# A decoder step on one core: the convolution's layer norm in two halves of the tokens

## The chip, the core and the metric

The kernel runs on one core of a Trainium2 chip. The metric is the device time of one execution in microseconds (us), the median of several runs; lower is better. All data is f32 except where said. TensorE (PE) multiplies matrices into PSUM, VectorE (DVE) and ScalarE (ACT) work on SBUF and PSUM, GpSimd (POOL) does some elementwise work and indirect DMAs, and SyncE (SP) issues most DMAs. Each engine runs its own instructions in the order written and waits on semaphores.

## The reference, cut to what matters

The program is one step of a two-layer decoder for 512 prompt tokens and 8 x 4 = 32 sampled tokens, 544 in all, of width 1024. Layer 0 is a convolution module and a mixture of experts (MoE), layer 1 differential attention and another MoE. The change lies in the layer norm inside the convolution module:

```
def layernorm(x, g, b):
    xf = x.astype(jnp.float32)
    mu = jnp.mean(xf, axis=-1, keepdims=True)
    xc = xf - mu
    y = xc * lax.rsqrt(jnp.mean(xc * xc, axis=-1, keepdims=True) + EPS)
    return (y * g + b)

def conv_module(xn, past, w_pw1, b_pw1, w_dw, b_dw, ln_g, ln_b, w_pw2, b_pw2):
    u = xn @ w_pw1 + b_pw1
    glu = u[..., :D_MODEL] * jax.nn.sigmoid(u[..., D_MODEL:])
    ...
    h = jax.nn.silu(layernorm(conv, ln_g, ln_b))
    return h @ w_pw2 + b_pw2, full[:, -(CONV_WIDTH - 1):]
```

The mean and the mean square are over the 1024 channels, for each token by itself.

## The kernel before, in words

In the convolution module the channels lie on the partitions: `cv` holds the convolution's result as KD = 8 tiles of 128 channels, each with NTOK = 544 tokens along the free dimension. A mean over channels is therefore a matmul: the weights `C("mean")` are a 128x128 matrix of 1/1024, and the eight tiles are accumulated into PSUM, so that every partition of the result holds the mean of each token. 544 f32 values do not fit one PSUM bank, so the helper `all_tokens` (L1115) issues two matmuls for a tile, one for each half of HTOK = 272 tokens, into two neighbouring banks; each f32 matmul shows as two rows in the trace.

There is no planner: the order on each engine is the order in which its block is written, and the blocks meet through semaphores. The stage, by engine:

- PE (block at L1635): the first pointwise product, then for tiles 4 to 7 the depthwise convolution as matmuls (`conv_product`, L1648), and `mean(m)` (L1660): tiles 0 to 2 in between, tiles 3 to 7 at the end (L1704), into banks 6 and 7, then one signal `mean`. Then for each tile the mean of its squares (`sq`, L1709), into banks 0 and 1, and one signal `var`. Then `pw2_rows` (L1069), the second pointwise product: eight products of 128 tokens by 512 columns, of which the first four (tokens 0 to 255) are taken tile by tile as `conv_h` tells that the tile is there, and the other four whole; then the sampled tokens.
- DVE: the taps of tiles 0 to 3, the sampled tokens' convolution, then from L1869 on: wait for `mean`, eight subtractions of 128x544 (L1872), wait for `var`, add the epsilon (L1874), wait for the root, reciprocal (L1876), eight scalings (L1879). Behind that it adds the product's rows to the residual (`row_added`, L1091).
- ACT: squares of the eight tiles (L1774), the root (L1776), Silu with gain and bias of the eight tiles into `xT` (L1779). The root and Silu need different function tables, and a table load stands ahead of each; the load waits for nothing but ACT's own order.
- SP and POOL: SP has by then issued the second product's weights (L1493) and the first experts' (L1521); POOL has added a bias to the residual (L1585). Neither waits for anything in the layer norm.

Behind the product come the router (transposes L1021 and logits L1129), and the MoE of layer 0 (L1150 to L1178), then attention and the second MoE. The next weights that SP loads (L1521, slots 2 and 3) wait for the product's end.

Of the kernel before, what the change touches and what calls it, by code (L numbers as in the profile page):

```python
# [47 lines left out]
EPS = 1e-6  # L48
# [67 lines left out]
def program(nc, a, o, scratch):  # L116

    with ExitStack() as ctx:
        def sb(name, shape, dt=F32):
# [15 lines left out]


        IN_ORDER = {
            "pe_conv": (("state_t", 2 * KD), ("pw1_mm", KD), ("last_t", 2), ("mean", 1), ("var", 1)),
            "dve_ln": (("centred", KD), ("var_eps", 1), ("scaled", KD)),
            "act_conv": (("sig", KD), ("last_rows", 4), ("sq", KD), ("ln_sd", 1), ("conv_h", KD)),  # L140
            "pe_qkv": (("k_mm", NH), ("v_mm", N_ROWS), ("k_back", 2 * NT), ("q_mm", NH)),
            "dve_qkv": (("lam_sum", 1), ("v_done", N_ROWS), ("q_dve", NH)),
            "act_qkv": (("kT", NH), ("k_rows", 2 * NT), ("q_act", NH), ("lam_exp", 1)),
# [56 lines left out]
        def C(name):  # L200
            s, w = CCOL[name]
            return con[:, s:s + w]
# [866 lines left out]
        def pw2_rows(pe):  # L1069

            w = [RG((c + 2) * SLOT, 4096).rearrange("p (k n) -> p k n", k=KD) for c in range(2)]

            def product(n, k):
                i, c = n // 2, n % 2
                mm = pe.matmul(ps[PW2_BANKS[n % 4]], xT[:, k, 128 * i:128 * i + 128], w[c][:, k, :], start=(k == 0), stop=(k == KD - 1))  # L1075
                if k == KD - 1:
                    mm.then_inc(sem("pw2_mm"), 1)

            for k in range(KD):
                pe.wait_ge(sem("conv_h"), at("conv_h", k + 1))  # L1080
                for n in range(4):
                    product(n, k)
            for n in range(4, 8):
                if n - 3 > 0:
                    pe.wait_ge(sem("pw2_add"), at("pw2_add", n - 3))
                for k in range(KD):
                    product(n, k)
            pe.wait_ge(sem("pw2_add"), at("pw2_add", 5))
            sampled_rows(pe, ps[PW2_BANKS[0]], xTd, w).then_inc(sem("pw2_mm"), 1)
# [545 lines left out]
        @block.tensor  # L1635
        def _(pe):
            pe.wait_ge(sem("con_in"), at("con_in", 16))
            turn_pe(pe, "mix0", xhat, NT)

            def state_turned(k):  # L1640

                for b in range(2):
                    if k > 0:
                        pe.wait_ge(sem(f"past{b}"), at(f"past{b}", k))
                    pe.transpose(ps[6 + b][:, 0:120], state[0:120, b, 128 * k:128 * k + 128], ident[0:120, 0:120]).then_inc(sem("state_t"), 1)
            wait_turned(pe, "mix0")

            def conv_product(n):  # L1648

                m = PE_CONV[n]  # L1650
                pe.wait_ge(sem(f"shifted{n % 3}"), at(f"shifted{n % 3}", 64 * (n // 3 + 1)))
                pe.wait_ge(sem("tapw"), at("tapw", n + 1))
                for q in range(TAPQ):
                    rows = 128 if q < TAPQ - 1 else 32 * (CONVW % 4)
                    for b in range(4):
                        mm = pe.matmul(ps[PE_CONV_BANK[n]][32 * b:32 * b + 32, :], tapw[0:rows, n % 3, b, q, :], shifted[0:rows, n % 3, b, 4 * q:4 * q + SEQ],  # L1656
                                       start=(q == 0), stop=(q == TAPQ - 1), tile_position=(0, 32 * b))
                mm.then_inc(sem("pe_taps"), 1)

            def mean(m):  # L1660
                if m in PE_CONV:
                    pe.wait_ge(sem("conv_pe"), at("conv_pe", PE_CONV.index(m) + 1))
                else:
                    pe.wait_ge(sem("conv"), at("conv", m + 1))
                pe.wait_ge(sem("conv_s"), at("conv_s", m + 1))
                return all_tokens(pe, 6, C("mean"), cv, m)

            for m in range(KD):
                c = m // 2
                if m % 2 == 0:  # L1670
                    pe.wait_ge(sem(f"w_pw1_{c}"), at(f"w_pw1_{c}", 32))
                if m - 1 > 0:
                    pe.wait_ge(sem("glu"), at("glu", m - 1))
                if m == 1:

                    pe.wait_ge(sem("past0"), at("past0", KD))
                    pe.wait_ge(sem("past1"), at("past1", KD))
                w = RG(c * SLOT, 4096).rearrange("p (k b n) -> p k b n", k=KD, b=2)
# [24 lines left out]

            for m in range(3, KD):  # L1704
                mm = mean(m)
            mm.then_inc(sem("mean"), 1)
            for m in range(KD):
                pe.wait_ge(sem("sq"), at("sq", m + 1))
                mm = all_tokens(pe, 0, C("mean"), sq, m)  # L1709
            mm.then_inc(sem("var"), 1)  # L1710

            for c in range(2):
                pe.wait_ge(sem(f"w_pw2_{c}"), at(f"w_pw2_{c}", 16))
            pw2_rows(pe)
            for l in LAYERS:
                moe_pe(pe, l)
                if l == 0:
                    attention_pe(pe)

        @block.scalar  # L1720
        def _(act):
# [47 lines left out]
                act.copy(last_p[0:32, 512 * half:512 * half + 512], ps[LAST_BANKS[0]][0:32, :]).then_inc(sem("last_rows"), 1)  # L1769
                act.copy(last_s[0:32, 512 * half:512 * half + 512], ps[LAST_BANKS[1]][0:32, :]).then_inc(sem("last_rows"), 1)  # L1770
            conv_tile(3)
            for m in range(KD):
                act.wait_ge(sem("centred"), at("centred", m + 1))
                act.activation(sq[:, m, :], cv[:, m, :], ACT.Square).then_inc(sem("sq"), 1)  # L1774
            act.wait_ge(sem("var_eps"), at("var_eps", 1))
            act.activation(lnr, lnr, ACT.Sqrt).then_inc(sem("ln_sd"), 1)  # L1776
            for m in range(KD):
                act.wait_ge(sem("scaled"), at("scaled", m + 1))
                act.activation(xT[:, m, :], cv[:, m, :], ACT.Silu, bias=P("ln_b")[:, m:m + 1], scale=P("ln_g")[:, m:m + 1]).then_inc(sem("conv_h"), 1)  # L1779
            for i in range(NT):  # L1780
                act.wait_ge(sem("pw2_add"), at("pw2_add", min(2 * (i + 1), N_ROWS)))
                row_squares(act, "ffn0", i)
# [15 lines left out]
        def _(v):  # L1798
# [67 lines left out]
            glu(KD - 1)  # L1866
            for m in PE_CONV:
                conv_sampled(m)
            v.wait_ge(sem("mean"), at("mean", 1))  # L1869
            v.wait_ge(sem("conv_s"), at("conv_s", KD))  # L1870
            for m in range(KD):
                v.tensor_tensor(halves(cv[:, m, :]), halves(cv[:, m, :]), two_banks(6), ALU.subtract).then_inc(sem("centred"), 1)  # L1872
            v.wait_ge(sem("var"), at("var", 1))
            v.tensor_scalar(halves(lnr), two_banks(0), EPS, None, ALU.add).then_inc(sem("var_eps"), 1)  # L1874
            v.wait_ge(sem("ln_sd"), at("ln_sd", 1))
            link(v, v.reciprocal(lnr, lnr))  # L1876
            v.wait_ge(sem("centred"), at("centred", KD))
            for m in range(KD):
                v.tensor_tensor(cv[:, m, :], cv[:, m, :], lnr, ALU.mult).then_inc(sem("scaled"), 1)  # L1879
            v.wait_ge(sem("bias_added"), at("bias_added", NT))  # L1880

            v.wait_ge(sem("conv_h"), at("conv_h", KD))
# [66 lines left out]
```

## Time and profile before

| what | value |
|---|---|
| median of 3 runs | 1401.61 us (1400.88 to 1401.88) |
| the profiled execution, own time | 1404.37 us |
| its span, first to last instruction | 1402.5 us |
| PE busy | 1225.8 us, 87% of the span |
| DVE, ACT, POOL busy | 475.7, 281.3, 129.3 us |
| mean granted clock of PE | 0.937 |

A row of the timeline gives the start in us from the span's start, the duration, the engine, the line, what is written and read, and in brackets the idle time before it with what ended it. The chain of waits is the sequence of work that ended last, followed back from the end. The granted clock is the share of TensorE's full speed that the throttle allowed: 1.00 or 0.50. Lines L... are those of the kernel before, unless the text says otherwise; the change moves later lines by 1 to some 16.

### The profile page before, as it was taken

How to read it: one execution, taken by the hardware profiler on the slowest of the kernel's cores; microseconds unless marked ns; L12 is line 12 of the kernel's file. 1: busy time of each engine (PE TensorE's matmuls, PEld its weight loads, DVE VectorE, ACT ScalarE, POOL GpSimd, SP SyncE). 2: the span in 40 equal slices, each digit the busy share in tenths (PEclk: the TensorE clock that was granted, in tenths of full speed). 3: DMA queues.
4: the chain of work that ended last, by engine and by line, in shares of the span. 5: the costliest groups of instructions: out<-in, count | busy, mean ns of one | idle time of the engine just before them, and what ended most of it. 6: DMA issues, size and time to landing. Idle time of an engine off the chain costs nothing.

```text
span 1402.5 us, 16279 instructions
## 1 busy us (share of the span) xinstructions
PE 1225.8 (87%) x6066; PEld 750.1 (53%) x6066; DVE 475.7 (34%) x1087; ACT 281.3 (20%) x728; POOL 129.3 (9%) x107
## 2 busy tenths in 40 slices
PE   5999979989999936999989998787899789999970
PEld 4888444734444415854767776555634634444430
DVE  3799541231122125001017765312203412112115
ACT  4024341100111113000115665111210200111112
POOL 0101500031000020000011110000000031000003
PEclk9999999879999977999999999888999699999995
DMA  9504550604999975001214445787676716999915
GB/s 317 205 15 105 168 179 0 238 13 147 366 370 369 317 263 207 0 15 48 80 55 154 137 122 178 285 324 288 202 271 225 258 46 217 374 370 368 350 60 206
DMA packets 139656, 277.47 MB, mean 198 GB/s; under 512 B 7415, under 2 KB 85432, under 8 KB 139558
## 3 DMA queue, kind: packets, MB, share of 16 engines
q1 hardware_dynamic: 126518, 231.77, 48.2%
q0 software_dynamic: 8160, 26.78, 5.3%
q10 hardware_dynamic: 4896, 17.83, 3.1%
q8 instruction: 52, 0.85, 0.2%
q14 instruction: 30, 0.25, 0.0%
HBM read 241.81 MB, written 35.41 MB: 198 GB/s over the span
## 4 chain that ended last, share of the span: by engine, by line
PE 78%; DVE 6%; DMA 6%; issue 4%; ACT 2%; POOL 2%; SPq 2%; POOLq 0%; ACTq 0%; DVEq 0%
PE banks L1118 18%; PE banks L1160 16%; PE banks L1178 8%; PE banks L1075 4%; PE banks L368 4%; PE banks L448 4%; PE banks L456 4%; PE banks L555 4%; DMA work<-in_cache_k 2%; PE banks L1150 2%; PE banks L1656 2%; PE banks L1129 2%; PE banks L1021 2%; PE banks L520 2%; POOL owner L1600 1%
## 5 line engine op out<-in xcount | busy, mean ns | idle before, releaser
L1160 PE MATMUL banks<-ring,work 128*128 128x512 f32 x512 | 226.9, 596 | 5.9 <-DVE work L1389 5.9
L1118 PE MATMUL banks<-xT,ring 128*128 128x272 f32 x768 | 179.6, 394 | 0.8 <-DVE xT L1044 0.8
L1160 PEld LDWEIGHTS banks<-ring,work 128*128 128x128 f32 x512 | 97.6, 191 | 128.3 <-issue 128.3
L1118 PEld LDWEIGHTS banks<-xT,ring 128*128 128x128 f32 x768 | 145.3, 191 | 30.5 <-DVE xT L1044 1.0
L1389 DVE TENSOR_TENSOR work<-banks,par 128x512 f32<-128x512 f32 x64 | 41.2, 686 | 255.5 <-PE banks L1150 255.5
L1178 PE MATMUL banks<-ring,work 128*128 128x512 f32 x256 | 115.6, 594 | 2.0 <-ACT work L1246 2.0
L448 PE MATMUL banks<-con,work 128*128 128x128 f32 x512 | 76.0, 296 | 32.4 <-DMA work<-in_cache_k 30.4
L1834 DVE SCALAR_TENSOR_TENSOR xhat<-work,par,xhat 128x512 f32<-128x512 f32 x120 | 91.1, 809 | 1.6
L448 PEld LDWEIGHTS banks<-con,work 128*128 128x128 f32 x512 | 60.3, 151 | 58.5 <-DMA work<-in_cache_k 34.3
L456 PE MATMUL banks<-ring 128*64 128x128 f32 x1024 | 73.8, 290 | 0.0
L1178 PEld LDWEIGHTS banks<-ring,work 128*128 128x128 f32 x256 | 46.1, 190 | 48.8 <-issue 45.9
L836 DVE COPY ring<-banks 128x512 f32<-128x512 f32 x64 | 44.2, 691 | 80.6 <-PE banks L448 80.4
L1240 ACT ACTIVATE work<-banks 128x256 f32<-128x256 f32 x32 | 12.3, 385 | 278.2 <-PE banks L1160 278.2
L456 PEld LDWEIGHTS banks<-ring 128*64 128x64 f32 x1024 | 58.2, 143 | 11.3 <-issue 9.6
L655 ACT COPY ring<-banks 128x512 f32<-128x512 f32 x64 | 37.5, 586 | 133.3 <-PE banks L448 133.2
L1075 PE MATMUL banks<-ring,xT 128*128 128x512 f32 x128 | 56.7, 605 | 6.8 <-ACT xT L1779 6.8
L1113 PE MATMUL banks<-con 128*128 128x512 f32 x132 | 62.3, 633 | 0.0
L1118 PE MATMUL banks<-work,ring 128*128 128x272 f32 x256 | 58.8, 392 | 0.0
L1600 POOL DMA_INDIRECT owner<-ids,slot_i x20 | 19.2, 959 | 429.1 <-DVE slot_i L1372 423.7
L555 PE MATMUL banks<-ring,work 128*128 128x512 f32 x128 | 56.9, 598 | 0.0
L967 ACT ACTIVATE junk<-resid 128x1024 f32<-128x1024 f32 (+1 forms) x25 | 26.4, 1056 | 148.3 <-DVE resid L1096 95.3
L1610 POOL DMA_INDIRECT work<-rows,tokrow x32 | 30.2, 942 | 277.2 <-PE banks L1150 273.4
(256 smaller groups left out, 1359.2 us busy)
## 6 DMA issues: line engine op xcount, KB each, us to landing
ring<-in_moe_w_gate SPq DMA_DIRECT2D x34, 1024.0 KB, 8.4
ring<-in_moe_w_up SPq DMA_DIRECT2D x34, 1024.0 KB, 11.0
ring<-in_moe_w_down SPq DMA_DIRECT2D x34, 1024.0 KB, 13.2
work<-in_cache_k SPq DMA_DIRECT2D x64, 512.0 KB, 3.8
ring<-in_cache_v SPq DMA_DIRECT2D x64, 512.0 KB, 5.3
y_rows<-work ACTq DMA_DIRECT2D x34, 512.0 KB, 6.9
ring<-in_conv_w_pw SPq DMA_DIRECT2D x8, 1024.0 KB, 13.4
ring<-in_w_kv SPq DMA_DIRECT2D x4, 2048.0 KB, 10.1
```

The lines of the kernel that those rows point to most:

```text
L368: mm = pe.matmul(ps[n % 4][0:ROWS[i], :], xT[:, k, 128 * i:128 * i + ROWS[i]], w[:, k, :], start=(k == 0), stop=(k == KD - 1))
L448: mm = pe.transpose(ps[b][:, 128 * h:128 * h + 128], kring[:, g % 4, c0:c0 + 128], ident)
L456: mm = pe.matmul(ps[4 + p // 4][64 * j:64 * j + 64, c0:c0 + 128], qdec[:, 2 * pair + j, h, :], kp[n % 2][j][:, h, :], start=(h == 0), stop ...
L555: mm = pe.matmul(ps[WO_BANKS[n % 4]], oT[:, k, 128 * i:128 * i + 128], wo[c][:, k, :], start=(k == 0), stop=(k == KD - 1))
L836: v.tensor_copy(kp[n % 2][j][:, 0:4, :], ps[0][:, :].rearrange("p (h n) -> p h n", h=4)).then_inc(sem("kp0"), 1)
L1075: mm = pe.matmul(ps[PW2_BANKS[n % 4]], xT[:, k, 128 * i:128 * i + 128], w[c][:, k, :], start=(k == 0), stop=(k == KD - 1))
L1113: pe.matmul(ps[7], ident, con[:, 0:512], start=True, stop=True)
L1118: mm = pe.matmul(ps[b + c][:, 0:HTOK], w, x[:, k, HTOK * c:HTOK * c + HTOK], start=(k == 0), stop=(k == KD - 1))
L1160: mm = pe.matmul(ps[2 + par_][:, :], xgT[:, k, :], gu[:, k, :], start=(k == 0), stop=(k == KD - 1))
L1178: mm = pe.matmul(ps[5 + c][:, :], hT[:, f, :], dn[:, f, 512 * c:512 * c + 512], start=(f == 0), stop=(f == 1))
L1389: v.tensor_tensor(xgT[:, 4 * b:4 * b + 4, :], ps[b][:, :].rearrange("p (k s) -> p k s", k=4), gT[:, 4 * b:4 * b + 4].unsqueeze(2).broadcas ...
L1834: i = v.scalar_tensor_tensor(out, gp[:, m, x:x + SEQ], wdw[:, m, x:x + 1], out, ALU.mult, ALU.add)
```

## The change

PE, DVE and ACT treat the tokens in two halves of 272. PE accumulates the means of the first half over tiles 3 to 7, signals, and then those of the second half; likewise the variances. DVE subtracts in 16 pieces, half by half, then adds the epsilon and inverts for the first half, scales four tiles of it, adds the epsilon for the second half, scales the other four, inverts the second half and scales its eight tiles. ACT squares 16 pieces, takes two roots, and applies Silu in 16 pieces, the first half's eight first. The product's first four groups wait for the first half's Silus alone; one wait for all 16 stands ahead of the other four.

```
 pw2_rows:
                 pe.wait_ge(sem("conv_h"), at("conv_h", k + 1))
                 for n in range(4):
                     product(n, k)
+            pe.wait_ge(sem("conv_h"), at("conv_h", 2 * KD))
             for n in range(4, 8):
 PE:
+            def half_mean(m, c, b, x):
+                return pe.matmul(ps[b + c][:, 0:HTOK], C("mean"), x[:, m, HTOK * c:HTOK * c + HTOK], start=(m == 0), stop=(m == KD - 1))
...
-            for m in range(3, KD):
-                mm = mean(m)
-            mm.then_inc(sem("mean"), 1)
-            for m in range(KD):
-                pe.wait_ge(sem("sq"), at("sq", m + 1))
-                mm = all_tokens(pe, 0, C("mean"), sq, m)
-            mm.then_inc(sem("var"), 1)
+            for c in range(2):
+                for m in range(3, KD):
+                    if c == 0:
+                        ready(m)
+                    mm = half_mean(m, c, 6, cv)
+                mm.then_inc(sem("mean"), 1)
+            for c in range(2):
+                for m in range(KD):
+                    pe.wait_ge(sem("sq"), at("sq", KD * c + m + 1))
+                    mm = half_mean(m, c, 0, sq)
+                mm.then_inc(sem("var"), 1)
 ACT:
-            for m in range(KD):
-                act.wait_ge(sem("centred"), at("centred", m + 1))
-                act.activation(sq[:, m, :], cv[:, m, :], ACT.Square).then_inc(sem("sq"), 1)
-            act.wait_ge(sem("var_eps"), at("var_eps", 1))
-            act.activation(lnr, lnr, ACT.Sqrt).then_inc(sem("ln_sd"), 1)
-            for m in range(KD):
-                act.wait_ge(sem("scaled"), at("scaled", m + 1))
-                act.activation(xT[:, m, :], cv[:, m, :], ACT.Silu, bias=P("ln_b")[:, m:m + 1], scale=P("ln_g")[:, m:m + 1]).then_inc(sem("conv_h"), 1)
+            for c in range(2):
+                for m in range(KD):
+                    act.wait_ge(sem("centred"), at("centred", KD * c + m + 1))
+                    act.activation(sq[:, m, tokens(c)], cv[:, m, tokens(c)], ACT.Square).then_inc(sem("sq"), 1)
+            for c in range(2):
+                act.wait_ge(sem("var_eps"), at("var_eps", c + 1))
+                act.activation(lnr[:, tokens(c)], lnr[:, tokens(c)], ACT.Sqrt).then_inc(sem("ln_sd"), 1)
+            for c in range(2):
+                for m in range(KD):
+                    act.wait_ge(sem("scaled"), at("scaled", KD * c + m + 1))
+                    act.activation(xT[:, m, tokens(c)], cv[:, m, tokens(c)], ACT.Silu, bias=P("ln_b")[:, m:m + 1], scale=P("ln_g")[:, m:m + 1]).then_inc(sem("conv_h"), 1)
 DVE (centre, variance, inverse and scale issue the four steps for one half):
+            centre(0)
+            centre(1)
+            v.wait_ge(sem("centred"), at("centred", 2 * KD))
+            variance(0)
+            inverse(0)
+            for m in range(4):
+                scale(0, m)
+            variance(1)
+            for m in range(4, KD):
+                scale(0, m)
+            inverse(1)
             for m in range(KD):
...
+                scale(1, m)
```

How the order of instructions stands on DVE between the sampled tokens' convolution and the addition of the product's rows; `xhat` is the memory of `cv`, `work` that of `lnr`. Before:

```order
L1872 TENSOR_TENSOR xhat<-xhat,banks 128x544 [waits conv_s,pe_conv]
L1872 TENSOR_TENSOR xhat<-xhat,banks 128x544 x7
L1874 TENSOR_SCALAR work<-banks 128x544 [waits pe_conv]
L1876 RECIPROCAL work<-work 128x544 [waits act_conv]
L1879 TENSOR_TENSOR xhat<-xhat,work 128x544 [waits dve_ln,dve_chain]
L1879 TENSOR_TENSOR xhat<-xhat,work 128x544 x7
L1096 TENSOR_TENSOR resid<-banks,resid 128x512 [waits pw2_mm,act_conv,bias_added]
```

And there now:

```order
L1891 TENSOR_TENSOR xhat<-xhat,banks 128x272 [waits pe_conv,conv_s]
L1891 TENSOR_TENSOR xhat<-xhat,banks 128x272 x7
L1891 TENSOR_TENSOR xhat<-xhat,banks 128x272 [waits pe_conv]
L1891 TENSOR_TENSOR xhat<-xhat,banks 128x272 x7
L1895 TENSOR_SCALAR work<-banks 128x272 [waits pe_conv,dve_ln]
L1899 RECIPROCAL work<-work 128x272 [waits act_conv]
L1902 TENSOR_TENSOR xhat<-xhat,work 128x272 [waits dve_chain]
L1902 TENSOR_TENSOR xhat<-xhat,work 128x272 x3
L1895 TENSOR_SCALAR work<-banks 128x272 [waits pe_conv]
L1902 TENSOR_TENSOR xhat<-xhat,work 128x272 x4
L1899 RECIPROCAL work<-work 128x272 [waits act_conv]
L1902 TENSOR_TENSOR xhat<-xhat,work 128x272 [waits dve_chain]
```

Each step stands there twice on half the columns, and the second half's epsilon stands behind four scalings of the first half.

On ACT at the same place, from the last convolution tile to the first squares of the next norm, before:

```order
L1756 ACTIVATE xhat<-banks,par 128x512 [waits pe_taps]
L1774 ACTIVATE work<-xhat 128x544 [waits dve_ln] x8
L1776 ACT_TABLE_LOAD
L1776 ACTIVATE work<-work 128x544 [waits dve_ln]
L1779 ACT_TABLE_LOAD
L1779 ACTIVATE xT<-xhat,par 128x544 [waits dve_ln] x8
L967 ACTIVATE junk,small<-resid 128x1024 [waits pw2_add]
```

And there now:

```order
L1767 ACTIVATE xhat<-banks,par 128x512 [waits pe_taps]
L1788 ACTIVATE work<-xhat 128x272 [waits dve_ln] x16
L1791 ACT_TABLE_LOAD
L1791 ACTIVATE work<-work 128x272 [waits var_eps] x2
L1795 ACT_TABLE_LOAD
L1795 ACTIVATE xT<-xhat,par 128x272 [waits scaled] x16
L967 ACTIVATE junk,small<-resid 128x1024 [waits pw2_add]
```

Both roots stand together behind one table load, and all Silus behind the second load, so the first half's first Silu is behind the second half's root.

On PE the matmuls of that stage from the last convolution product (L1657 now) to the second pointwise product, as they stand now:

```order
L1657 MATMUL banks<-ring 32x512 x31
L1662 MATMUL banks<-xhat,con 128x272 [waits conv_s,conv]
L1662 MATMUL banks<-xhat,con 128x272 [waits conv_s,conv_pe] x4
L1662 MATMUL banks<-xhat,con 128x272 x5
L1662 MATMUL banks<-work,con 128x272 [waits act_conv] x16
L1075 MATMUL banks<-ring,xT 128x512 [waits act_conv,chunk1,chunk0]
```

Their number is that of before, 10 and 16; what moved is that the two halves of a tile no longer stand side by side.

## Rows read from the trace of the kernel before

**Rows 1.** The page's chain that ended last: share of the span by engine.

```profile
PE 78%; DVE 6%; DMA 6%; issue 4%; ACT 2%; POOL 2%; SPq 2%; POOLq 0%; ACTq 0%; DVEq 0%
```

**Rows 2.** The chain in order of time, 175 to 200 us: start, us, what.

```profile
175.92 4.79 PE banks L1118 x20
...
180.74 0.73 DVE xhat L1872
...
181.50 0.67 ACT work L1774
...
182.21 7.61 PE banks L1118 x32
...
189.84 0.73 DVE work L1874
...
190.60 0.66 ACT work L1776
...
191.29 3.56 DVE work L1876
...
195.64 0.85 ACT xT L1779
```

**Rows 3.** The timeline of the layer norm and the product behind it.

```profile
180.74 5.14 DVE L1872 TENSOR_TENSOR xhat<-xhat,banks 128x544 f32<-128x544 f32 x8 [20.13 <-PE banks L1118]
...
186.59 1.28 ACT L1776 ACT_TABLE_LOAD   x1
...
191.28 1.28 ACT L1779 ACT_TABLE_LOAD   x1
...
196.62 56.66 PE L1075 MATMUL banks<-ring,xT 128*128 128x512 f32 x128 [6.82 <-ACT xT L1779]
```

**Rows 4.** DVE's groups by line and shape: xcount, busy us, mean ns, idle before.

```profile
L1389 DVE TENSOR_TENSOR work<-banks,par 128x512 f32<-128x512 f32 x64 | 41.2, 686 | 255.5 <-PE banks L1150 255.5
L1396 DVE TENSOR_TENSOR work<-banks,work 128x256 f32<-128x256 f32 x32 | 13.3, 414 | 0.0
...
L1872 DVE TENSOR_TENSOR xhat<-xhat,banks 128x544 f32<-128x544 f32 x8 | 5.1, 714 | 20.1 <-PE banks L1118 20.1
...
L1876 DVE RECIPROCAL work<-work 128x544 f32<-128x544 f32 x1 | 3.6, 3553 | 0.7 <-ACT work L1776 0.7
...
L767 DVE RECIPROCAL small<-small 128x32 f32<-128x32 f32 x1 | 0.4, 355 | 1.4 <-ACT small L628 1.4
```

**Rows 5.** ACT's groups by line and shape, columns as in rows 4.

```profile
L655 ACT COPY ring<-banks 128x512 f32<-128x512 f32 x64 | 37.5, 586 | 133.3 <-PE banks L448 133.2
...
L1246 ACT COPY work<-banks 128x256 f32<-128x256 f32 x32 | 11.7, 367 | 1.9 <-PE banks L1166 1.9
...
L1779 ACT ACTIVATE xT<-xhat,par 128x544 f32<-128x544 f32 x8 | 6.0, 826 | 3.1 <-DVE xhat L1879 3.1
...
L1774 ACT ACTIVATE work<-xhat 128x544 f32<-128x544 f32 x8 | 5.1, 657 | 4.8 <-DVE xhat L1872 4.8
```

**Rows 6.** Windows: us, busy PE, PEld, DVE, ACT, POOL (instructions), PEclk, DMA, GB/s.

```profile
196.62:199.62 3.00, 3.00 (x4) 1.45 (x5) 3.00 (x6) 3.00 (x5) 0.00 (x0) 0.50 0.00 0
946.83:951.66 4.83, 0.00 (x0) 0.00 (x0) 0.35 (x2) 0.00 (x0) 0.00 (x0) 0.89 0.97 373
951.66:957.38 5.72, 5.72 (x34) 4.73 (x34) 1.39 (x2) 0.59 (x1) 0.00 (x0) 0.50 1.02 413
666.83:669.00 2.17, 0.00 (x1) 0.00 (x1) 0.00 (x0) 0.64 (x2) 0.00 (x0) 1.00 1.00 404
669.00:675.00 6.00, 6.00 (x31) 4.92 (x32) 0.00 (x0) 2.56 (x5) 0.00 (x0) 1.00 0.60 210
```

**Rows 7.** Window of the router's transposes and logits, columns as in rows 6.

```profile
262.54:267.89 5.35, 5.35 (x47) 4.96 (x47) 2.43 (x4) 1.37 (x2) 0.00 (x0) 1.00 1.06 380
```

**Rows 8.** The chain in order of time, 262 to 276 us.

```profile
264.00 1.31 PE banks L1129 x10
...
269.72 1.87 PE banks L1129 x10
```

More of the change, by code:

```diff
@@ L137, in program @@
         IN_ORDER = {
-            "pe_conv": (("state_t", 2 * KD), ("pw1_mm", KD), ("last_t", 2), ("mean", 1), ("var", 1)),
-            "dve_ln": (("centred", KD), ("var_eps", 1), ("scaled", KD)),
-            "act_conv": (("sig", KD), ("last_rows", 4), ("sq", KD), ("ln_sd", 1), ("conv_h", KD)),
+            "pe_conv": (("state_t", 2 * KD), ("pw1_mm", KD), ("last_t", 2), ("mean", 2), ("var", 2)),
+            "dve_ln": (("centred", 2 * KD),),
+            "act_conv": (("sig", KD), ("last_rows", 4), ("sq", 2 * KD), ("ln_sd", 2), ("conv_h", 2 * KD)),
             "pe_qkv": (("k_mm", NH), ("v_mm", N_ROWS), ("k_back", 2 * NT), ("q_mm", NH)),
@@ L1658, in conv_product, with ready @@
                 mm.then_inc(sem("pe_taps"), 1)
-            def mean(m):
+            def half_mean(m, c, b, x):
+                return pe.matmul(ps[b + c][:, 0:HTOK], C("mean"), x[:, m, HTOK * c:HTOK * c + HTOK], start=(m == 0), stop=(m == KD - 1))
+            def ready(m):
                 if m in PE_CONV:
@@ L1665, in mean @@
                 pe.wait_ge(sem("conv_s"), at("conv_s", m + 1))
-                return all_tokens(pe, 6, C("mean"), cv, m)
+            def mean(m):
+                ready(m)
+                all_tokens(pe, 6, C("mean"), cv, m)
             for m in range(KD):
@@ L1702, in _ @@
             conv_product(3)
-            for m in range(3, KD):
-                mm = mean(m)
-            mm.then_inc(sem("mean"), 1)
-            for m in range(KD):
-                pe.wait_ge(sem("sq"), at("sq", m + 1))
-                mm = all_tokens(pe, 0, C("mean"), sq, m)
-            mm.then_inc(sem("var"), 1)
+            for c in range(2):
+                for m in range(3, KD):
+                    if c == 0:
+                        ready(m)
+                    mm = half_mean(m, c, 6, cv)
[5 more added lines that the diff above has]
+                mm.then_inc(sem("var"), 1)
             for c in range(2):
@@ L1771, in _, with tokens @@
             conv_tile(3)
-            for m in range(KD):
-                act.wait_ge(sem("centred"), at("centred", m + 1))
-                act.activation(sq[:, m, :], cv[:, m, :], ACT.Square).then_inc(sem("sq"), 1)
-            act.wait_ge(sem("var_eps"), at("var_eps", 1))
-            act.activation(lnr, lnr, ACT.Sqrt).then_inc(sem("ln_sd"), 1)
-            for m in range(KD):
-                act.wait_ge(sem("scaled"), at("scaled", m + 1))
-                act.activation(xT[:, m, :], cv[:, m, :], ACT.Silu, bias=P("ln_b")[:, m:m + 1], scale=P("ln_g")[:, m:m + 1]).then_inc(sem("conv_h"), 1)
+            def tokens(c):
+                return slice(HTOK * c, HTOK * c + HTOK)
+            for c in range(2):
[9 more added lines that the diff above has]
+                    act.activation(xT[:, m, tokens(c)], cv[:, m, tokens(c)], ACT.Silu, bias=P("ln_b")[:, m:m + 1], scale=P("ln_g")[:, m:m + 1]).then_inc(sem("conv_h"), 1)
             for i in range(NT):
@@ L1868, in _, with tokens, centre, variance @@
                 conv_sampled(m)
-            v.wait_ge(sem("mean"), at("mean", 1))
-            v.wait_ge(sem("conv_s"), at("conv_s", KD))
-            for m in range(KD):
[L1872 to L1879, printed above, removed]
+            def tokens(c):
+                return slice(HTOK * c, HTOK * c + HTOK)
+            def centre(c):
+                v.wait_ge(sem("mean"), at("mean", c + 1))
+                for m in range(KD):
+                    v.tensor_tensor(cv[:, m, tokens(c)], cv[:, m, tokens(c)], ps[6 + c][:, 0:HTOK], ALU.subtract).then_inc(sem("centred"), 1)
+            def variance(c):
+                v.wait_ge(sem("var"), at("var", c + 1))
+                v.tensor_scalar(lnr[:, tokens(c)], ps[c][:, 0:HTOK], EPS, None, ALU.add).then_inc(sem("var_eps"), 1)
+            def inverse(c):
+                v.wait_ge(sem("ln_sd"), at("ln_sd", c + 1))
+                link(v, v.reciprocal(lnr[:, tokens(c)], lnr[:, tokens(c)]))
+            def scale(c, m):
+                v.tensor_tensor(cv[:, m, tokens(c)], cv[:, m, tokens(c)], lnr[:, tokens(c)], ALU.mult).then_inc(sem("scaled"), 1)
+            v.wait_ge(sem("conv_s"), at("conv_s", KD))
+            centre(0)
[9 more added lines that the diff above has]
+            inverse(1)
+            for m in range(KD):
+                scale(1, m)
             v.wait_ge(sem("bias_added"), at("bias_added", NT))
```

## The prediction

> **What bounds the kernel now.** I read the page's chain first: TensorE (PE) holds 78% of it [rows 1], so what matters for this change is when PE gets its next piece of work. Then I read the chain in order of time where the convolution's layer norm stands [rows 2]: it runs in one strict line. PE's last means end at 180.74; VectorE (DVE) subtracts them, ScalarE (ACT) squares, PE forms the variance from 182.21 to 189.84; DVE adds the epsilon, ACT takes the root, DVE inverts (3.56 us alone) and scales, ACT applies Silu, and at 196.62 PE starts the second pointwise product [rows 3], which it then does without a break, 56.66 us. In this line PE stands still from 180.71 to 182.21, 1.5 us, and from 189.82 to 196.62, 6.8 us. Everything after 196.62 on the chain follows from PE's product. So the change is worth what it moves the start at 196.62, and what the granted clock does around it.
>
> **What is removed, added and moved.** No DMA is added or moved, and no queue of SP or POOL is passed; the number of matmuls is the same. PE does the 10 rows of the first half's means (five tiles, two passes each) before the 10 of the second, then 16 rows of each half's variance. DVE has 16 subtractions and 16 scalings of 272 columns for 8 and 8 of 544, two epsilons and two reciprocals for one each; ACT has 16 squares, 2 roots, 16 Silus. The table loads stay two.
>
> Prices of the halves. A DVE instruction of 512 columns takes 686 ns and one of 256 takes 414 ns [rows 4], so 1.06 ns a column: 272 columns less are 0.289 us. The eight subtractions take 5.14 us in all and 714 ns each [rows 3, 4], so they start (5.14 - 0.714)/7 = 0.632 us apart and overlap; a half takes 0.714 - 0.289 = 0.425 us and, if the overlap stays, starts 0.343 us after the one before. The same pace is taken for scaling. The epsilon on half costs 0.73 - 0.289 = 0.44. Reciprocal: (3553 - 355)/512 = 6.25 ns a column [rows 4], so 272 columns cost 3.553 - 1.699 = 1.85 us. ACT: (586 - 367)/256 = 0.86 ns a column [rows 5], 272 columns are 0.233 us: square 0.657 - 0.233 = 0.42, root 0.66 - 0.233 = 0.43, Silu 0.826 - 0.233 = 0.59 [rows 2, 5]. PE: 32 rows of variance take 7.61, 20 rows of means 4.79 [rows 2], so (7.61 - 4.79)/12 = 0.235 us a row.
>
> Now the line after the change, in us of the trace of before, with hand-overs of 0.02 to 0.03 between engines as in [rows 2]:
> - First half's means seen by DVE: 180.74 - 10 x 0.235 = 178.39.
> - Sixteen subtractions: 178.39 + 15 x 0.343 + 0.425 = 183.96. The second half's means (180.74) come before DVE wants them (178.39 + 8 x 0.343 = 181.13), so DVE does not wait.
> - PE goes from means to variance with no pause: the first square is there at about 179.3, PE comes at 180.74. First variance seen at 180.74 + 7.63 - 16 x 0.235 = 184.6, second at 188.4. PE's 1.5 us pause is gone.
> - ACT: last square ends at 183.96 + 0.03 + 0.42 = 184.41. The table load for the root, 1.28 us [rows 3], was hidden under PE's variance (186.59 to 187.87, with the root at 190.60). That cover is gone: the epsilon is ready at 185.05, the load ends at 185.71. The load is what is late next. First root ends at 186.16.
> - DVE: reciprocal to 188.05, then four scalings to 189.45, and only then the second epsilon, to 189.89, though its variance was there at 188.4.
> - ACT's order is what sets the end: root, root, load, Silu. The first half's Silu stands behind the second half's root. So second root 189.91 to 190.34, load to 191.64, first Silu to 192.23, and with the 0.13 from Silu to PE (195.64 + 0.85 to 196.62) the product starts at 192.38.
>
> Gain: 196.62 - 192.38 = **4.2 us**. The second half costs nothing behind that: its scalings stand behind the second reciprocal, its Silus end about 8 x 0.5 us after the first half's, near 200, while the wait for all sixteen stands ahead of the product's second 64 rows, after half of 56.66 us, near 221. That work of PE hides 21 us. If the cover were gone, 4 us of Silu would show.
>
> Two places with a choice. **The overlap of short DVE instructions.** In the trace eight of 714 ns would need 5.71 us end to end and take 5.14 [rows 3, 4], so each starts before the last has ended; I take the same 0.08 us of overlap for the halves. The Trainium skill (VectorE: DVE Perf Modes, "The DRAIN you can't avoid") says instead that the next op waits until the pipe is empty, which speaks against cutting instructions in two; the rows here disagree. By it the line would be that of the first rival below.
>
> **The clock after the pause.** The 6.8 us pause is followed by 3.00 us at granted clock 0.50 [rows 6], the lower level (1.2 GHz): 1.5 us lost. The new pause runs from 188.4 to 192.4, 4.0 us. No row has just this: after 4.83 us without a matmul PE got 0.50 for 5.72 us, after 2.17 us it kept 1.00 [rows 6]. So the loss lies between 0 and 2.9 us. The nearest row is the 4.83, so I take the lower level as given, and for its length 3.8 us, between 3.00 and 5.72 and nearer to the first, as that one is of this very product. Loss 1.9 for 1.5: 0.4 us of the gain goes. Net gain **3.8 us**.
>
> This is the sum against the profiled execution (span 1402.5, its own time 1404.37); the median of the runs shown, 1401.61, is less by 2.8 us, and I take the difference over to it: 1401.6 - 3.8 = **1397.8 us**. A measurement of this kernel can tell 0.2%, 2.8 us, from no change, so this forecast is faster by a little more than that.
>
> **Rivals.**
> - Short DVE instructions do not overlap: 0.425 apart, 15 subtractions and 4 scalings on the line, 19 x 0.082 = 1.6 us less gain: 1399.4. For it: each instruction has its fixed part. Against: the 5.14 us. Chance 0.10.
> - The shorter pause leaves PE at the full clock: 1.9 us more gain, 1395.9. For it: the 2.17 us pause with 1.00 after it. Against: 4.83 is nearer to 4.0 than 2.17 is. Chance 0.14.
> - The gain is given back by the clock at the router: the stage of transposes and logits has the full clock for its first 5.35 us, from 262.54 to 267.89 [rows 7], and the lower one behind that: ten logits take 1.31 us before and 1.87 after [rows 8]. If, begun 4 us earlier, it has the lower level from its start, the 5.35 us done at full clock become 5.35 x 1.87/1.31 = 7.6: 2.3 us back, 1400.1. For it: no work near it is denser than before. Against: nothing in the change touches that stage, and it may as well fall later. Chance 0.12.
> - Slower: a half costs as much as a whole, because the fixed part rules. Place: DVE's and ACT's halves on the line. With whole prices the subtractions end at 178.39 + 15 x 0.632 + 0.714 = 188.6, the root after its load at 191.2, the reciprocal (3.55) at 194.8, four scalings at 197.4, epsilon, root and load at 200.1, Silu and PE at 201.05: 4.4 us late, 1406.0. With ACT and reciprocal as forecast the gain is gone when DVE's starts lie 0.343 + 4.24/19 = 0.57 us apart. Against: 414 ns for 256 columns, with no overlap at all. Chance 0.04.
>
> That the change does not do what it says can be seen in the order of instructions: the halves are there on all three engines; only the first Silu's place behind both roots takes away part of it, and that is in the sum.
>
> **How the numbers follow.** Forecast 0.58, the rivals 0.10, 0.14, 0.12, 0.04, and 0.02 for what I do not see. The forecast alone reaches from 1397.4 (clock loss as now) to 1398.8 (5.72 us at 0.50, 1.4 us more). With the three rivals on the same side it is 1395.9 to 1400.1, and as I cannot price the end of later stages better than the 1.0 us by which the runs of before differ, I end the range at 1395.8 and 1400.2. Faster by over 0.2%, under 1398.8: nearly all of the forecast (0.55) and the full clock (0.14), less 0.01 for scatter, 0.68. Slower: 0.04. The rest 0.28.
>
> **What would show it.** In the profile of the changed kernel: subtractions starting 0.34 us apart; no pause of PE between means and variance; the table load for the root ending after the first epsilon; the first Silu right behind the second table load, at about 191.6; the product's first matmul at about 192.4, and in the windows behind it 0.50 for some 4 us; the steps after it each some 4 us earlier. The prediction is wrong if the product starts after 193.5, or if it starts at 192.4 and the router's stage ends less than 3 us earlier.

## The result

The changed kernel takes 1395.23 us (median of 13 runs, 1390.61 to 1400.20), the kernel before, timed beside it, 1401.91 us. The ratio is 0.994, its 95% interval 0.9922 to 0.9959: faster by 0.4 to 0.8%, that is 5.7 to 10.9 us (the means of the two sets lie 8.4 us apart, the medians 6.7). The forecast was 1397.8 with a range of 1395.8 to 1400.2. The direction was right; the gain of 6.7 us is larger than the 3.8 forecast, and the median lies 0.6 us under the range. Two more comparisons of the same two kernels gave 2.8 and 5.9 us by the medians (below), so the size differs between comparisons.

### The profile after: the layer norm

The chain in order of time of the changed kernel, 175 to 200 us (start, us, what); it answers to [rows 2]. All of it lies 0.27 us later than in the trace of before, as the convolution ends at 176.19 for 175.92.

```profile
176.19 2.50 PE banks L1662 x10
...
178.79 0.45 DVE xhat L1891
...
179.26 5.64 ACT work L1788 x16
...
184.92 1.28 ACT L1791
...
186.22 0.44 ACT work L1791
...
186.68 1.86 DVE work L1899
...
188.56 1.50 DVE xhat L1902 x4
190.06 0.36 DVE work L1895
...
190.45 0.43 ACT work L1791
...
190.89 1.28 ACT L1795
...
192.19 0.62 ACT xT L1795
...
192.95 7.08 PE banks L1075 x12
```

Both table loads stand on the chain now, at 184.92 and 190.89; in [rows 2] there is none. PE is on it only at the two ends. The first Silu follows on the second load with no wait for its data, which was scaled from 188.56 on.

The timeline of the same stretch, which answers to [rows 3]; its first line is the variance in the kernel before:

```profile
182.21 7.60 PE L1118 MATMUL banks<-work,con 128*128 128x272 f32 x32 [1.50 <-ACT work L1774]
```

```profile
178.79 5.65 DVE L1891 TENSOR_TENSOR xhat<-xhat,banks 128x272 f32<-128x272 f32 x16 [17.91 <-PE banks L1662]
...
180.80 7.50 PE L1662 MATMUL banks<-work,con 128*128 128x272 f32 x32
...
184.75 0.44 DVE L1895 TENSOR_SCALAR work<-banks 128x272 f32<-128x272 f32 x1 [0.31 <-PE banks L1662]
...
192.19 8.18 ACT L1795 ACTIVATE xT<-xhat,par 128x272 f32<-128x272 f32 x16
...
192.95 56.87 PE L1075 MATMUL banks<-ring,xT 128*128 128x512 f32 x128 [4.65 <-ACT xT L1795]
```

PE has no idle time in brackets before the variance, where it had 1.5 us, and 4.65 us before the product, where it had 6.82. The product starts 192.95 - 176.19 = 16.76 us behind the convolution's last matmuls; before it was 196.62 - 175.92 = 20.70.

The windows behind that, and the one of the router's stage (columns as in rows 6); they answer to [rows 6, 7]:

```profile
188.30:192.95 4.65, 0.00 (x1) 0.04 (x1) 4.62 (x11) 2.47 (x4) 0.00 (x0) 1.00 1.10 355
...
193.36:196.78 3.42, 3.42 (x5) 1.33 (x4) 3.12 (x9) 3.42 (x8) 0.00 (x0) 0.50 0.47 188
...
258.40:271.96 13.56, 13.56 (x120) 12.72 (x120) 3.66 (x7) 4.03 (x5) 0.00 (x0) 1.00 1.08 371
```

The router's stage in the trace of before, its first piece in the chain and its end behind [rows 7]:

```profile
261.86 0.68 PE banks L1011 x8
```

```profile
267.89:281.30 13.41, 13.41 (x67) 12.85 (x66) 1.23 (x4) 2.66 (x3) 0.00 (x0) 0.50 1.03 380
```

In the changed kernel the product begins at 1.00 for 0.41 us and then has 3.42 us at 0.50. The router's stage keeps 1.00 to its end and takes 13.56 us; before, its clock fell at 267.89, and it took 281.30 - 261.86 = 19.44.

### Where the 7.5 us between the two profiles lie

The spans are 1402.5 and 1395.0 us. Stage by stage, from the marks in the two chains: the convolution ends 0.27 later; its end to the product's start takes 3.94 less; the product's start to the router's first transpose 65.24 and 65.45, 0.21 more; the router's stage 5.87 less; from there to the end 1.84 more. So in this pair the layer norm gives half, and more than that comes from a stage whose instructions the change leaves as they were.

### The profile page after: what moved, and what is told of

Read it like the earlier page. It is cut to its first block, busy times and chain, and to the rows that moved or that the text cites. A ratio compares the mean times of both kernels' runs of the same rounds, so it can differ in the third digit from the quotient of the medians.

```text
span 1395.0 us, 16315 instructions
## 1 busy us (share of the span) xinstructions
PE 1223.7 (88%) x6066; PEld 747.5 (54%) x6066; DVE 476.8 (34%) x1105; ACT 284.3 (20%) x745; POOL 128.1 (9%) x107
## 4 chain that ended last, share of the span: by engine, by line
PE 78%; DMA 6%; DVE 6%; issue 4%; ACT 3%; SPq 2%; POOL 2%; POOLq 0%; ACTq 0%; DVEq 0%
PE banks L1119 17%; PE banks L1161 16%; PE banks L1179 8%; PE banks L1075 4%; PE banks L448 4%; PE banks L368 4%; PE banks L456 4%; PE banks L555 4%; DMA work<-in_cache_k 2%; PE banks L1151 2%; PE banks L1657 2%; PE banks L1021 2%; PE banks L1130 2%; PE banks L520 2%; POOL owner L1601 1%
## 5 line engine op out<-in xcount | busy, mean ns | idle before, releaser
L1601 POOL DMA_INDIRECT owner<-ids,slot_i x20 | 19.2, 959 | 421.8 <-DVE slot_i L1373 416.4
```

## The experiments

Theories, as the expectations name them: **R** or **P**, the router's clock is set by where its stage begins, and so by the program; **N**, it differs between executions and the change has no part in it. On the layer norm: ACT's order and the table loads set the product's start.

One table for all profiles taken (us; read from the chain and the clock of each): start of the product behind the end of the convolution; how long PE ran at 0.50 after that start; length of the router's stage; how far behind the stage's start its clock fell ("at the end": within 0.5 us of the end; "none": not in the stage).

| kernel | product | at 0.50 | router | fall |
|---|---|---|---|---|
| before, first profile | 20.70 | 3.00 | 19.44 | 6.03 |
| before_again | 20.70 | 3.48 | 19.22 | 6.26 |
| before_third | 20.70 | 6.19 | 18.16 | 7.63 |
| before_later | 20.70 | 3.44 | 13.57 | at the end |
| before_fill | 20.70 | 5.80 | 16.84 | none |
| before_fill_2 | 20.70 | 6.20 | 16.83 | none |
| changed, first profile | 16.76 | 3.42 | 13.57 | at the end |
| after_again | 16.76 | 3.41 | 19.09 | 6.41 |
| after_third | 16.77 | 3.15 | 19.38 | 6.11 |
| after_fourth | 16.76 | 2.93 | 19.48 | 6.00 |
| after_later | 16.77 | 3.41 | 19.38 | 6.10 |
| after_fill | 16.76 | 3.41 | 16.99 | at the end |
| after_fill_2 | 16.76 | 3.41 | 16.83 | none |
| front_halves | 19.00 | 5.30 | 15.81 | 10.58 |
| tail_halves | 21.28 | 4.93 | 15.96 | 10.40 |
| eps_early | 15.36 | 0 | 19.04 | 6.48 |
| table_early | 15.77 | 3.41 | 18.22 | 7.56 |
| both_early | 15.20 | 3.41 | 18.45 | 7.31 |

### The same two kernels once more

> The kernel before, unchanged, profiled once more. Theory R (the router's clock): the product starts about 20.8 us after the last convolution matmuls again, and the router's stage (first transpose to last logit, 19.4 us in the first profile, 13.6 us in that of the change) again catches the lower clock in part, since its place against the throttle is set by the program. Theory N (scatter): the stage lasts anything from 13.6 to 20 us, as the place against the throttle differs from one execution to the next; the span moves with it by up to 6 us.

> The changed kernel, profiled once more. Theory R: the router's stage at granted clock 1.00 from start to end again, 13.6 us. Theory N: it can fall to 0.50 in this execution, with up to 20 us. Both: the product starts 3.6 to 4.0 us sooner behind the convolution than in the kernel before.

Measured: before_again span 1402.4, after_again 1398.8, one time each of 1404.24 and 1400.63. Here the changed kernel's router falls, as in the kernel before. The windows of after_again:

```profile
258.19:264.60 6.41, 6.41 (x58) 5.97 (x59) 2.68 (x4) 1.37 (x2) 0.00 (x0) 1.00 1.07 376
264.60:277.29 12.69, 12.69 (x64) 12.13 (x63) 0.99 (x3) 2.66 (x3) 0.00 (x0) 0.50 1.06 390
```

With both stages falling alike, the spans differ by 3.6 us: the size forecast. R, in the form that the program alone sets the clock, falls, since one kernel shows both cases.

### The router's clock held: a filled stage

```
                 if k == KD - 1:
                     mm.then_inc(sem(f"logits@{l}"), 1)
+                if l == 0:
+                    pe.matmul(ps[7][:, 0:256], ident, con[:, 0:256], start=True, stop=True)
```

> The kernel before with one more matmul of 128x256 behind each tile's logits in layer 0's router (its result is not used), to keep TensorE dense there; 8 x 0.43 = 3.4 us of matmuls. If the density of that stage decides its clock, it stays at 1.00 and the stage takes 13.6 + 3.4 = 17.0 us against 19.4 in the first profile: up to 2.4 us faster than the kernel before. If not, it falls all the same: 3.4 to 5 us slower.

> The changed kernel with the same added matmuls. Theory R and N: with the clock held in the router's stage the difference to the other filled kernel is the layer norm's own 3.7 us, and this kernel is some 3.4 us slower than the changed one where that had 1.00 without help. A rival, that the change gains more elsewhere by itself, expects 6 us or more between the two filled kernels.

Measured, before_fill: 1400.38 us against 1402.23 (ratio 0.9994, 0.9976 to 1.0011); after_fill: 1395.99 (0.996, 0.9944 to 0.9976). The difference of the two medians is 4.4 us. The same pair again on another chip, with the unfilled kernels beside it:

> The kernel before with a matmul of 128x256 behind each tile's logits in layer 0's router, once more. The stage at 1.00 again, 16.8 to 17.0 us, in its profile. It is the reference for the next one.

> The changed kernel with the same added matmuls. With the router's clock held, the difference to the other filled kernel on this chip is the layer norm's own: 3.7 us, from 3 to 4.5, by every theory so far. 6 us or more would mean a gain that none of them names.

> The changed kernel, unfilled, beside them. Theory P1 (the change moves the router's stage to a place where it keeps the full clock more often): 5.5 to 7 us under the kernel before, clearly more than the filled pair's difference. Theory P2 (chance): 3 to 4.5 us under it, as the filled pair.

> The kernel before, one more profile. P1: the router's stage falls, 6.0 to 6.5 us behind its start, as in both profiles so far. P2: it may as well keep 1.00. Both: product 20.7 us behind the convolution.

Measured against 1403.58 us of the kernel before (26 runs): before_fill_2 1401.98 (0.9987, 0.9969 to 1.0005), after_fill_2 1396.06 (0.9947, 0.9929 to 0.9964), after_fourth 1397.67 (0.9962, 0.994 to 0.9984). The router's window of before_fill_2 (starting 263.22) and that of after_fill_2 (starting 258.44):

```profile
263.22:280.05 16.83, 16.83 (x135) 15.48 (x136) 3.66 (x7) 4.03 (x5) 0.00 (x0) 1.00 1.07 381
```

```profile
258.44:275.27 16.83, 16.83 (x135) 15.48 (x136) 3.66 (x7) 4.03 (x5) 0.00 (x0) 1.00 1.07 380
```

The stage is of one length in both, and the difference of the medians is still 5.9 us (6.3 by the means, with an uncertainty of 2.1, twice the standard error): over the 4.5 expected, though that uncertainty reaches down to 4.2. The unfilled pair gives the same 5.9. So P1 finds no support: in this comparison no gain by the router can be seen. Of the unfilled profiles, the kernel before fell in three of three, the changed one in three of four; that is too few to say whether the change helps there.

What the first profile of before did not show stands in before_third, around the product and in the router:

```profile
189.50:196.28 6.78, 0.00 (x0) 0.03 (x1) 6.02 (x5) 2.92 (x4) 0.00 (x0) 0.70 0.78 276
196.28:202.47 6.19, 6.19 (x8) 2.58 (x9) 3.43 (x6) 4.98 (x7) 0.00 (x0) 0.50 0.00 0
...
263.11:270.74 7.63, 7.63 (x69) 7.13 (x70) 2.67 (x4) 1.92 (x3) 0.00 (x0) 1.00 1.07 372
270.74:281.27 10.53, 10.53 (x53) 10.06 (x52) 0.99 (x3) 2.11 (x3) 0.00 (x0) 0.50 1.06 393
```

After the same pause of 6.8 us the product has 6.19 us at 0.50, for 3.00 in [rows 6]. The pause itself has 0.70 in the mean, so the lower level had begun inside it, where it costs nothing; in the first profile of the changed kernel the pause has 1.00, and the clock falls 0.41 us behind the product's start. Over six profiles of kernels with the layer norm of before the lower level lasts 4.7 us on average (3.00, 3.48, 6.19, 3.44, 5.80, 6.20); over seven with that of the change 3.3 (3.42, 3.41, 3.15, 2.93 and three times 3.41). Half of the difference, 0.7 us, would be gained by the change, where the forecast had a loss of 0.4. Its uncertainty, twice the standard error of so few profiles, is 0.6.

The Trainium skill (TensorE: Matmul & The Clock Gate, "Part 1: The HAM clock gate") says that the number of matmuls that run at the lower clock before it rises differs between runs of one kernel; the 3.00 and 6.19 us of these traces agree.

### The router's stage begun later

before_later fills the time ahead of the router with four more matmuls, after_later with one and a half:

```
-            keep_clock(pe, 5)
+            keep_clock(pe, 9 if l == 0 else 5)
```

```
-            keep_clock(pe, 5)
+            keep_clock(pe, 6 if l == 0 else 5)
+            if l == 0:
+                pe.matmul(ps[7][:, 0:256], ident, con[:, 0:256], start=True, stop=True)
```

> The kernel before with nine instead of five filling matmuls of 128x512 ahead of layer 0's router (their results are not used): the router's stage begins some 2.7 us later against everything else. Theory P (place): whether the router's stage falls to the lower clock hangs on where it begins against the throttle, within a few tenths of a us; moved by this amount it keeps 1.00 and takes 13.6 us instead of 19.4, so the kernel is about 3 us FASTER than before, though it does 3.4 us more work. Theory N (scatter, nothing to do with place): it falls as before, and the kernel is 2.7 us slower.

> The changed kernel with one matmul of 128x512 and one of 128x256 more ahead of layer 0's router: its stage begins some 0.5 us later. Theory P: it now falls to the lower clock some 6 us behind its start, as in the kernel before, and takes 19 us: 3 to 6 us slower than the changed kernel, 1397 to 1400 us. Theory N: 0.5 us slower than the changed kernel, about 1395.8 us.

Measured, before_later: in its profile the stage is at 1.00 to the end, 13.57 us, and the span 1399.9, 2.6 us less than that of before with 3.4 us more work:

```profile
265.44:279.01 13.57, 13.57 (x121) 12.73 (x120) 3.66 (x7) 4.03 (x5) 0.00 (x0) 1.00 1.06 384
```

But its times run from 1393.47 to 1406.95 with a median of 1403.83 (ratio to before 0.9996, 0.9971 to 1.0021): neither the 3 us faster of P nor clearly the 2.7 slower of N. after_later: the fall 6.10 us behind the start, as P has it, 1400.17 us (0.9979, 0.9959 to 0.9999), but the changed kernel itself showed the same fall in three of its four profiles. As one program shows both cases, one profile of a moved start decides nothing: the pair is inconclusive on P, and nothing that follows rests on it.

### Which part of the change carries the gain

front_halves keeps the halves only up to the variance; its tail is that of before:

```
+            v.wait_ge(sem("var"), at("var", 2))
+            v.tensor_scalar(halves(lnr), two_banks(0), EPS, None, ALU.add).then_inc(sem("var_eps"), 1)
...
+            for m in range(KD):
+                v.tensor_tensor(cv[:, m, :], cv[:, m, :], lnr, ALU.mult).then_inc(sem("scaled"), 1)
```

tail_halves has the front of before and the changed tail:

```
+            for m in range(KD):
+                v.tensor_tensor(halves(cv[:, m, :]), halves(cv[:, m, :]), two_banks(6), ALU.subtract).then_inc(sem("centred"), 1)
...
             variance(0)
             inverse(0)
             for m in range(4):
                 scale(0, m)
             variance(1)
```

> The halves only as far as the variance: means, subtractions, squares and variance in two halves, then epsilon, root, reciprocal, scalings and Silus on all 544 tokens as before. If the sum of the prediction is right, only PE's pause of 1.5 us between means and variance goes: the product starts 19.2 us behind the convolution's last matmuls (before: 20.7, changed: 16.8). If the halving of the front carries the gain, it starts near 17.

> The halves only from the variance on: means, squares and variance on all tokens as before, then epsilon, root, reciprocal, scalings and Silus in halves in the changed kernel's order. If ACT's order rules (both roots, a table load, then the Silus), this part alone gives nothing, as the second epsilon still stands behind reciprocal and four scalings: product 21.0 to 21.2 us behind the convolution, 0.4 us LATER than before. If the shorter reciprocal carries the gain by itself, 19 us.

Measured: front_halves 19.00 us, 1.7 less than before, where 19.2 was expected; tail_halves 21.28, 0.6 more, where 21.0 to 21.2 was expected. Both lie within 0.2 us of the line of waits. The chain of front_halves from the end of the convolution on:

```profile
176.53 12.13 PE banks L1661 x52
...
188.76 0.73 DVE work L1905
...
190.20 3.56 DVE work L1907
...
194.55 0.85 ACT xT L1792
```

PE runs means and variance in one piece, 12.13 us, and that is all that is gained. The chain of tail_halves behind its variance:

```profile
189.04 0.45 DVE work L1891
...
189.52 0.44 ACT work L1787
...
189.98 1.86 DVE work L1895
...
191.87 1.50 DVE xhat L1898 x4
193.37 0.36 DVE work L1891
...
193.75 0.43 ACT work L1787
...
194.20 1.28 ACT L1791
```

The reciprocal is 1.7 us shorter. In its place stand four scalings (one before), the second epsilon, the second root, and the load, which used to run beside the reciprocal. The parts alone come to 1.7 - 0.6 = 1.1 us, the whole to 3.94: the tail's halves pay only where the front delivers the first variance well before the second (in the changed kernel DVE takes the first at 184.75, PE stops at 188.30), so that reciprocal and scalings of the first half run while PE is still at the second. Their single times, 1396.39 and 1396.55, cannot settle that: in both profiles the router's stage fell only 10.4 to 10.6 us behind its start.

### Taking the next two items off the line

eps_early puts DVE's second epsilon ahead of all scalings; table_early loads the root's table ahead of the squares; both_early does both:

```
-            for m in range(4):
-                scale(0, m)
             variance(1)
-            for m in range(4, KD):
+            for m in range(KD):
                 scale(0, m)
```

```
+            act.activation(stat["sd"][0:1, 0:1], stat["sd"][0:1, 0:1], ACT.Sqrt)
             for c in range(2):
                 for m in range(KD):
                     act.wait_ge(sem("centred"), at("centred", KD * c + m + 1))
```

> The changed kernel with DVE's second epsilon ahead of the first half's scalings instead of behind four of them. If ACT's order (both roots, table load, then all Silus) sets the product's start, as the prediction has it, the second root ends at 189.5 instead of 190.9 and the product starts 1.4 us sooner, 15.3 us behind the convolution's last matmuls instead of 16.8. If something else sets it, it starts where it did. The total follows, give or take the router's clock.

> The changed kernel with one root of a single unused element ahead of the squares, so that the root's table is loaded while ACT waits for the first subtraction. If the table load is what is late next, as the prediction has it, the first root ends at 185.65 instead of 186.65 and the product starts 1.0 us sooner, 15.8 us behind the convolution's last matmuls. If the load was hidden after all, it starts where it did.

Measured: product 15.36 us behind the convolution with eps_early, 15.77 with table_early, 1.40 and 0.99 less than the changed kernel. The chain of table_early, where no load stands between squares and root:

```profile
176.13 8.46 PE banks L1662 x36
...
184.69 0.45 DVE work L1896
...
185.17 0.44 ACT work L1792
...
185.63 1.86 DVE work L1900
```

The windows of eps_early at the pause and behind it:

```profile
188.34:191.53 3.19, 0.00 (x1) 0.04 (x1) 3.16 (x10) 2.47 (x4) 0.00 (x0) 1.00 1.10 349
191.53:195.00 3.47, 3.47 (x8) 1.59 (x9) 3.44 (x6) 3.47 (x8) 0.00 (x0) 1.00 1.04 385
```

After a pause of 3.19 us the clock did not fall. eps_early takes 1395.49 us (0.9942, 0.9919 to 0.9965), table_early, timed once, 1394.71.

> The changed kernel with both: the second epsilon ahead of all scalings, and the root's table loaded ahead of the squares. By the line of waits the product starts 15.1 us behind the convolution, 1.65 us before that of the changed kernel, and PE's pause is 3 us: it then keeps 1.00 as with the early epsilon alone, another 1.7 us. Total 2.5 to 3.5 us faster than the changed kernel, give or take the router's clock. A rival: the moved start puts the router's stage where it falls more often, and the total is the same.

> The changed kernel, once more, beside the kernel before and the last version on the same chip. Theory P: product 16.8 us behind the convolution in any execution; the router's stage either 13.6 us at 1.00 or 19 us with a fall 6 to 6.5 us behind its start. The times spread over 10 us as before, the median 5 to 8 us under that of the kernel before; by the layer norm alone 3.7.

Measured against 1400.08 us of the kernel before (23 runs): both_early 1395.84 (0.9963, 0.994 to 0.9985), after_third 1397.28 (0.9976, 0.9959 to 0.9993). The product came at 15.20 us, near the 15.1 expected; that it would keep 1.00 did not hold, as its windows show:

```profile
187.50:190.39 2.89, 0.00 (x1) 0.03 (x1) 2.89 (x9) 2.47 (x4) 0.00 (x0) 1.00 1.10 349
190.39:194.88 4.49, 4.49 (x7) 1.96 (x8) 4.46 (x9) 4.49 (x10) 0.00 (x0) 0.62 0.88 321
```

A pause shorter than that of eps_early is followed by 3.41 us at 0.50. The total of both_early is 1.4 us under that of the changed kernel on the same chip, 2.5 by the means of 12 runs each with an uncertainty of 2.7 (twice the standard error, from the spread of those runs): a better start for the product is shown, a better time is likely and not shown.

## Why the prediction missed, step by step

- **First half's means, subtractions.** Forecast 178.39, that is 2.47 us behind the convolution, and a pace of 0.343; measured 2.60 and (5.65 - 0.43)/15 = 0.348. Right. The rival without overlap is out: 16 instructions of 0.43 us would take 6.9. The Trainium skill's rule weighed there (VectorE: DVE Perf Modes, "The DRAIN you can't avoid") has an exception in the same section, that an instruction which is not held starts earlier; these subtractions, 0.43 us long and 0.348 apart, fall under it.
- **No pause of PE before the variance.** Right (timeline above); front_halves shows it to be worth 1.7 us alone, 1.5 forecast.
- **The table load for the root is late next.** Right: the first epsilon is done at 185.19 (184.75 + 0.44), the load ends at 186.20; table_early gains 0.99 by moving it.
- **ACT's order sets the end.** Right: eps_early gains 1.40 by bringing the second root forward alone.
- **The product starts at 192.38, a gain of 4.2 us.** Measured 16.76 us behind the convolution where 16.46 was forecast: 3.94 us gained in each profile. The missing 0.3 us is spread over the line: 0.13 in the means, 0.1 in DVE's pace of 0.348 over nineteen starts, the rest in hand-overs.
- **The second half is hidden.** Right: the last Silu ends at 200.37 (192.19 + 8.18), and PE does not stop in 56.87 us.
- **The clock after the pause: a loss of 0.4 us.** That the lower level follows the pause was right, the length was not a fixed one. In the first pair it was a loss of 0.21 us (65.45 less 65.24), of the sign forecast. But the term took the first profile's 3.00 us at 0.50 as what the kernel before always pays, and guessed 3.8 for the change. Six profiles of the old layer norm have 3.00 to 6.20, mean 4.7; seven of the new one 2.93 to 3.42, mean 3.3. By these averages the term is a gain of 0.7 us, with an uncertainty of 0.6, and the sum becomes 3.94 + 0.7 = 4.6 us where 3.8 stood. One profiled execution gives a length at the lower clock that another does not repeat.
- **The router's stage.** The prediction counted it as unchanged, and as a rival only with a loss of 2.3 us; that it may as well go the other way was said and given no price. It went the other way in the profile that came with the result: 5.87 of the 7.5 us between the two spans. A rival of that sign, some 6 us under the forecast, was missing, and with it the reach of the range below 1395.8, which the measured 1395.23 misses.
- **The scatter of the later stages, taken as 1.0 us.** This is the step that left the range too narrow. The 1.0 us came from three executions of the kernel before (1400.88 to 1401.88); the thirteen measured with the result reach from 1399.16 to 1408.88. The times follow the clock: over 89 executions of the kernel before and 37 of the changed one, within either kernel, a mean granted clock lower by 0.001 goes with 1.4 us more. The changed kernel's thirteen with the result have 0.9422 in the mean, its twelve beside both_early and its twelve in after_fourth 0.9404 and 0.9403. By that the first measurement was lucky by some 2.6 us (an estimate: 0.0019 at 1.4 us for 0.001); the other two medians, 1397.28 and 1397.67, lie inside the range. In which stages the thirteen kept the clock is not known: one of them has a profile, and there it was the router's.
- **Slower by whole-priced halves; full clock after the pause.** Both out: 272 columns take 0.43 for 0.71 us, and the lower level came in every profile of the changed layer norm.

What is shown: 3.94 us by the line, in every profile. What fits but rests on averages of few profiles: another 0.7 by the clock behind the pause. The three comparisons of the two kernels give 6.7, 2.8 and 5.9 us by the medians, with 95% intervals of 5.7 to 10.9, 1.0 to 5.7 and 2.2 to 8.4; the filled pairs give 4.4 and 5.9. So 4.6 lies inside the second and third intervals and under the first, whose changed kernel had the higher clock. What stays open is whether the change also makes the router keep the full clock more often. The legs behind the router (to the end 1121.25 before, 1123.09 in the change's first profile) move by as much as the effect looked for: over all profiles they lie between 1116.3 and 1125.1 us, so the times alone can't settle it.

## What to carry to other kernels

Halving the tokens of a serial chain over several engines pays where the first half's late steps run beside the second half's early ones: neither part gave here what the whole did. Before such an edit, write down each engine's order and look for the item that waits for both halves, since that one (here the second root, ahead of every Silu) limits the gain, and for what the old waits had hidden (here the table load). For a term that hangs on the granted clock, read several executions or give both signs a price; a single profile shows one draw. And take the scatter that a range needs from more than three executions: three of this kernel lay within 1.0 us, thirteen within 9.7.

## What was not expected of the hardware

The same program, unchanged, had its router's stage at 1.00 for all of its 13.57 us in one execution and fell to 0.50 after 6.0 to 6.4 us in three others, 5.5 to 5.9 us longer. Pauses of 3.19 and 2.89 us at the same place were followed by no lower level in the first and by 3.41 us of it in the second, so the length of the pause alone does not tell.
